# Hybrid decoder layer: attention steps in pairs, first rows ahead of products, three w_out slabs in memory of later values, more bf16 weight copies

### What is the reference?

```python
a = rms_norm(h, norm1_g[l])
z = a @ w_in[l]                                             # (B, S, IN_COLS)
q, k, v, u, sv, gates = jnp.split(z, split_points, axis=-1)
q = apply_rope(rms_norm(q.reshape(bsz, seq, N_ATT_HEADS, 2, ATT_HEAD_DIM), q_norm_g[l]), cos, sin)
k = apply_rope(rms_norm(k.reshape(bsz, seq, N_ATT_HEADS, 2, ATT_HEAD_DIM), k_norm_g[l]), cos, sin)
...
o = diff_attention(q, k, v, lam)     # softmax(q1 k1) v - lam softmax(q2 k2) v, causal
o = rms_norm(o, subln_g[l]) * (1.0 - lam_init)
att_branch = o.reshape(bsz, seq, ATT_WIDTH) @ w_att_out[l]  # (B, S, D)
sgu = spatial_gating(jax.nn.gelu(u, approximate=False), jax.nn.gelu(sv, approximate=False),
                     sgu_norm_g[l], sgu_norm_b[l], sgu_w[l], sgu_b[l])
sgu_branch = sgu @ w_sgu_out[l]                             # (B, S, D)
g_att, g_sgu = jnp.split(jax.nn.sigmoid(gates + b_gate[l]), N_BRANCHES, axis=-1)
h = h + (g_att * att_branch + g_sgu * sgu_branch) @ w_out[l]
c = rms_norm(h, norm2_g[l])
up = causal_dwconv(c @ w_up[l], conv_w[l], conv_b[l])        # (B, S, 2*D_FF)
gate_ff, val_ff = jnp.split(up, 2, axis=-1)
h = h + (jax.nn.gelu(gate_ff, approximate=False) * val_ff) @ w_down[l]
```

### What was edited?

Attention takes two steps at a time: the scores of steps n+2 and n+3 together, once the exponential of step n+1 is done, then the woven gate products of the pair, then the values of steps n and n+1. The weaving of gate products is done by pairs and has no pause between groups. The first row norms: the transposes of rows 0, 1 and 2 come before the first v product, those of row 3 before the second, and the first v slab is requested once row 1 has landed. Three w_out slabs of tile 0 are loaded during its gate slabs into `vv`, in the part that holds values of later tiles, and their column of ones is set again after they are read. Two w_out slabs are copied to bf16 in tile 0; six w_out and four v slabs in tile 1; eight "ga", four "gs" and four w_att_out slabs in tile 2, which tile 3 reads.

```diff
--- before.py
+++ after.py
@@ -26,6 +26,13 @@
 IDENT, ROT, BONES, TRI, ONES = range(5)
 SC_GQA, SC_GQB, SC_GKA, SC_GKB, SC_SUBG, SC_NLAM, SC_EPS, SC_T0, SC_T1, SC_T2 = range(10)
 MERGE_ORDER = (4, 0, 1, 2, 3, 5, 6, 7)
+EARLY = 3
+
+COPIED = ([("wo", b) for b in (3, 4)],
+          [("wo", b) for b in (5, 6, 7, 0, 1, 2)] + [("v", b) for b in range(4)],
+          [("ga", b) for b in (4, 0, 1, 2, 3, 5, 6, 7)] + [("gs", b) for b in range(4, 8)] + [("at", b) for b in (4, 0, 1, 2)],
+          [])
+FIRST_ROWS = ((0, 1, 2), (3,), (), ())
 
 
 class Counts:
@@ -136,7 +143,8 @@
     out_d = nc.dram_tensor("out", [SEQ, D], F32, kind="ExternalOutput").ap()
     h_d = nc.dram_tensor("h_mid", [SEQ, D], F32, kind="Internal").ap()
     wob_d = nc.dram_tensor("w_out_bf", [8, 128, 16 * 256], BF16, kind="Internal").ap()
-    vb_d = nc.dram_tensor("w_v_bf", [4, 128, 16 * 256], BF16, kind="Internal").ap()
+    win_bf_d = nc.dram_tensor("w_in_bf", [INC // 256, 128, 16 * 256], BF16, kind="Internal").ap()
+    wab_d = nc.dram_tensor("w_att_bf", [8, 128, 8 * 256], BF16, kind="Internal").ap()
 
     st = contextlib.ExitStack()
     with st:
@@ -222,17 +230,16 @@
 
         def woven(ti):
 
-            seq = steps(ti)
+            n_pairs = len(steps(ti)) // 2
             todo = [(("gs", ti, j), 16) for j in range(1, 8)] + [(("sg", ti, j), 8) for j in range(8)]
-            each = sum(size for _, size in todo) / len(seq)
-            parts = [[] for _ in seq]
-            ends = [[] for _ in seq]
-            at, done, due, rest_step = 0, 0, 0.0, False
-            for n in range(len(seq)):
+            each = sum(size for _, size in todo) / n_pairs
+            parts = [[] for _ in range(n_pairs)]
+            ends = [[] for _ in range(n_pairs)]
+            at, done, due = 0, 0, 0.0
+            for n in range(n_pairs):
                 due += each
                 take = int(due + 1e-6)
-                if rest_step or at == len(todo) or take < 1:
-                    rest_step = False
+                if at == len(todo) or take < 1:
                     continue
                 key, size = todo[at]
                 take = min(size - done, take)
@@ -241,7 +248,7 @@
                 done += take
                 if done == size:
                     ends[n].append(key)
-                    at, done, rest_step = at + 1, 0, True
+                    at, done = at + 1, 0
             if done:
                 key, size = todo[at]
                 parts[-1].append((key, done, size))
@@ -253,22 +260,42 @@
 
 
         plan = []
+        first_block = {"q": 0, "k": 4, "v": 8, "u": 12, "sv": 16, "ga": 20, "gs": 28}
+
+        def slab_source(nm, ti, b):
+
+            copied = any((nm, b) in COPIED[t] for t in range(NTILE) if t < ti or (t == ti and nm == "wo"))
+            if nm == "wo":
+                return (wob_d if copied else w_out_d)[b]
+            if nm == "at":
+                return (wab_d if copied else w_att_d)[b]
+            return (win_bf_d if copied else w_in_d)[first_block[nm] + b]
+
+        def copy_place(nm, b):
+
+            if nm == "wo":
+                return wob_d[b], w_out_d[b]
+            if nm == "at":
+                return wab_d[b], w_att_d[b]
+            return win_bf_d[first_block[nm] + b], w_in_d[first_block[nm] + b]
+
         for ti in range(NTILE):
-            for nm, base in (("v", 2048), ("q", 0), ("k", 1024), ("sv", 4096), ("u", 3072)):
+            for nm in ("v", "q", "k", "sv", "u"):
                 for b in range(4):
-                    plan.append(((nm, ti, b), vb_d[b] if nm == "v" and ti > 1 else w_in_d[base // 256 + b], 16, 256))
+                    plan.append(((nm, ti, b), slab_source(nm, ti, b), 16, 256))
             for jp in range(4):
-                plan.append((("gs", ti, jp), w_in_d[28 + jp], 16, 256))
+                plan.append((("gs", ti, jp), slab_source("gs", ti, jp), 16, 256))
             for jp in range(4):
                 plan.append((("sg", ti, jp), w_sgu_d[jp], 8, 256))
             for jp in MERGE_ORDER:
-                plan.append((("ga", ti, jp), w_in_d[20 + jp], 16, 256))
+                plan.append((("ga", ti, jp), slab_source("ga", ti, jp), 16, 256))
                 if jp >= 4:
-                    plan.append((("gs", ti, jp), w_in_d[28 + jp], 16, 256))
+                    plan.append((("gs", ti, jp), slab_source("gs", ti, jp), 16, 256))
                     plan.append((("sg", ti, jp), w_sgu_d[jp], 8, 256))
-                plan.append((("at", ti, jp), w_att_d[jp], 8, 256))
+                plan.append((("at", ti, jp), slab_source("at", ti, jp), 8, 256))
             for b in range(8):
-                plan.append((("wo", ti, b), w_out_d[b] if ti == 0 and b > 4 else wob_d[b], 16, 256))
+                if ti or b >= EARLY:
+                    plan.append((("wo", ti, b), slab_source("wo", ti, b), 16, 256))
         for tc in range(2):
             for jj in range(0, NHC, 2):
                 plan.append((("upg", tc, jj), w_up_d[jj // 2], 16, 256))
@@ -279,7 +306,13 @@
                     plan.append((("dn", tc, cb, s), w_down_d[cb][:, 4096 * s:4096 * s + 512 * nk], nk, 512))
         slab_no = {key: n for n, (key, _, _, _) in enumerate(plan)}
 
+        def early_slab(b):
+
+            return vv[:, 130 * 32 * (b + 1):130 * 32 * (b + 1) + 4096]
+
         def wview(key):
+            if key[0] == "wo" and key[1] == 0 and key[2] < EARLY:
+                return early_slab(key[2]).rearrange("p (k n) -> p k n", k=16)
             n = slab_no[key]
             _, _, kd, ncol = plan[n]
             return wr[:, n % NS, 0:kd * ncol].rearrange("p (k n) -> p k n", k=kd)
@@ -338,7 +371,8 @@
             for b in range(4):
                 for c in range(4):
                     if ti == 0 and b == 0:
-                        bank_norm("n1", c)
+                        for n in FIRST_ROWS[c]:
+                            bank_norm("n1", n)
                     banks.turn(("v", ti, b, c))
             for n in range(16):
                 banks.turn(("qk", ti, n))
@@ -375,7 +409,7 @@
                 if j == 0:
                     for b in range(3):
                         banks.put(("acc", ti, hd, b), 4 + b)
-                for key, k0, k1 in parts[n]:
+                for key, k0, k1 in parts[n // 2] if n % 2 else ():
                     if k0 == 0:
                         banks.put(key, 7)
             banks.next = 0
@@ -547,15 +581,15 @@
                 e.wait_ge(*C.at(("read", "v", ti, 3, 2)))
                 e.wait_ge(*C.at(("read", "v", ti, 3, 3)))
                 gate_group(("gs", ti, 0))
-                for n in range(len(seq)):
-                    e.wait_ge(*C.at(("exp", ti, n)))
+                for n in range(0, len(seq), 2):
+                    e.wait_ge(*C.at(("exp", ti, n + 1)))
                     if n + 2 < len(seq):
                         scores(n + 2)
-                    for key, k0, k1 in parts[n]:
+                        scores(n + 3)
+                    for key, k0, k1 in parts[n // 2]:
                         gate_group(key, k0, k1)
-                    if n:
-                        values(n - 1)
-                values(len(seq) - 1)
+                    values(n)
+                    values(n + 1)
                 for key in rest:
                     gate_group(key)
 
@@ -568,7 +602,8 @@
                 for b in range(4):
                     for c in range(4):
                         if ti == 0 and b == 0:
-                            transposes("n1", c)
+                            for n in FIRST_ROWS[c]:
+                                transposes("n1", n)
                         if c == 0:
                             e.wait_ge(*C.at(("slab", ("v", ti, b))))
                         if b == 0:
@@ -667,21 +702,27 @@
 
         def gpsimd_program(e):
             for n, (slab, src, kd, ncol) in enumerate(plan):
-                if n == 1:
-                    e.wait_ge(*C.at(("row", "n1", 3)))
+                if n < 2:
+                    e.wait_ge(*C.at(("row", "n1", 1 + 2 * n)))
                 if n >= NS:
                     e.wait_ge(*C.at(slab_read(plan[n - NS][0])))
-                if slab == ("wo", 0, 0):
-                    e.wait_ge(*C.at(("cast", 4)))
-                if slab == ("wo", 1, 0):
-                    e.wait_ge(*C.at(("cast", 11)))
+                if slab[0] == "wo" and slab[2] == (0 if slab[1] else EARLY) and COPIED[slab[1]]:
+                    e.wait_ge(*C.at(("copied", slab[1]) + COPIED[slab[1]][-1]))
                 e.dma_start(out=wr[:, n % NS, 0:kd * ncol], in_=src).then_inc(*C.up(f"slab{n % NS}", ("slab", slab), 16))
-                if slab[0] in ("gs", "sg") and slab[1] < 2 and slab[2] < 4:
-                    b = slab[2] + (4 if slab[0] == "sg" else 0) + 5 * slab[1]
-                    if b < 8 and (slab[1] or b < 5):
-                        e.dma_start(out=wob_d[b], in_=w_out_d[b]).then_inc(*C.up("bf16_copies", ("cast", b), 16))
-                    elif slab[1] and b < 12:
```

(36 more changed lines are left out.)

### Where does the old version spend its time?

How to read it: one execution, slowest core, us unless ns; L and a number is a source line. 1 busy time by engine, 2 the same in 40 slices (tenths; PEclk the granted TensorE clock), 3 DMA queues, 4 the chain that set the end, 5 groups by cost and what they waited for, 6 DMA issues and landing times.

```text
span 3705.9 us, 54129 instructions; the slowest of 8 cores (3692.1 to 3705.9 us)
## 1 busy us (share of the span) xinstructions
PE 3611.3 (97%) x20872; PEld 1896.8 (51%) x20872; DVE 1427.8 (39%) x2165; ACT 1047.3 (28%) x1493; POOL 207.4 (6%) x392
## 2 busy tenths in 40 slices
PE   7989899999999999999999999999999999999999
PEld 4544666548555485554654444444444444444444
DVE  3562343623435234334334444441115555553001
ACT  2531135511565115674212222220102222221000
POOL 0000000000000000000000000000000000000000
PEclk9999999999999999999999999999999999999999
DMA  9898999999844998429964434456655434434564
GB/s 187 143 149 155 231 156 146 153 159 266 144 79 87 158 268 141 77 41 184 239 140 77 83 69 81 79 104 153 147 120 118 87 69 74 86 69 80 119 126 108
DMA packets 98314, 477.10 MB, mean 129 GB/s; under 512 B 11024, under 2 KB 11280, under 8 KB 54672
## 3 DMA queue, kind: packets, MB, share of 16 engines
q0 software_dynamic: 54720, 369.12, 56.7%
q1 hardware_dynamic: 43344, 104.51, 9.1%
HBM read 770.34 MB, written 46.14 MB: 220 GB/s over the span
## 4 chain that ended last, share of the span: by engine, by line
PE 91%; DMA 5%; ACT 1%; DVE 1%; issue 1%; SPq 0%; DVEq 0%; ACTq 0%; POOLq 0%
PE ps L645 33%; PE ps L475 26%; PE ps L660 16%; PE ps L487 10%; PE ps L536 3%; PE ps L523 2%; DMA sb_wr<-w_in 1%; DMA sb_wr<-w_sgu_out 1%; ACT sb_scr L898 1%; DMA sb_tf<-x 1%; DMA h_mid<-sb_tf 1%; DMA sb_scr<-h_mid 1%; PE ps L455 1%; DMA sb_scr<-x 0%; PE ps L462 0%
## 5 line engine op out<-in xcount | busy, mean ns | idle before, releaser
L645 PE MATMUL ps<-sb_kT,sb_wr 128*128 128x512 bf16 x5632 | 1216.1, 379 | 1.4 <-DVE sb_tf L1199 0.8
L645 PEld LDWEIGHTS ps<-sb_kT,sb_wr 128*128 128x128 bf16 x5632 | 550.9, 98 | 665.9 <-issue 2.1
L475 PE MATMUL ps<-sb_aT,sb_wr 128*128 128x512 bf16 x3584 | 824.2, 379 | 4.3 <-ACT sb_tg L832 2.5
L475 PEld LDWEIGHTS ps<-sb_aT,sb_wr 128*128 128x128 bf16 x3584 | 339.0, 98 | 421.5 <-issue 40.3
L940 ACT ACTIVATE sb_scr<-ps,sb_pp 128x1024 f32<-128x1024 f32 x176 | 212.0, 1204 | 1077.4 <-PE ps L645 1077.4
L1211 DVE SCALAR_TENSOR_TENSOR sb_scr<-ps,sb_pp,sb_scr 128x1023 f32<-128x1023 f32 x176 | 225.8, 1283 | 573.3 <-ACT sb_scr L940 573.3
L898 ACT ACTIVATE sb_scr<-ps 128x1024 bf16<-128x1024 f32 (+1 forms) x320 | 276.7, 896 | 96.1 <-PE ps L523 92.3
L487 PE MATMUL ps<-sb_wr,sb_mg 128*128 128x256 bf16 x2048 | 230.3, 275 | 16.6 <-DVE sb_tf L1199 15.9
L1243 DVE TENSOR_TENSOR sb_tf<-ps,sb_tf 128x512 f32<-128x512 f32 x64 | 44.3, 692 | 522.1 <-PE ps L660 522.1
L487 PE MATMUL ps<-sb_wr,sb_aT 128*128 128x256 bf16 x2048 | 231.2, 276 | 7.8 <-DVE sb_aT L966 7.8
L1217 DVE SCALAR_TENSOR_TENSOR sb_scr<-ps,sb_pp,sb_scr 128x1022 f32<-128x1022 f32 x176 | 225.6, 1282 | 12.9 <-DVE sb_carry L1214 0.4
(11 more groups left out here) (137 smaller groups left out, 2527.8 us busy)
## 6 DMA issues: line engine op xcount, KB each, us to landing
sb_wr<-w_in POOLq DMA_DIRECT2D x136, 1024.0 KB, 10.3
sb_wr<-w_up POOLq DMA_DIRECT2D x88, 1024.0 KB, 9.7
sb_wr<-w_down POOLq DMA_DIRECT2D x40, 1024.0 KB, 9.3
sb_wr<-w_out_bf POOLq DMA_DIRECT2D x29, 1024.0 KB, 9.3
sb_wr<-w_sgu_out POOLq DMA_DIRECT2D x32, 512.0 KB, 9.5
sb_wr<-w_att_out POOLq DMA_DIRECT2D x32, 512.0 KB, 9.5
sb_tf<-x SPq DMA_DIRECT2D x64, 256.0 KB, 9.3
h_mid<-sb_tf SPq DMA_DIRECT2D x64, 256.0 KB, 10.8
```

The source lines that it names most:

```text
L475: ins = e.matmul(bank(key), lhsT=wv[:, kc, half * 128:(half + 1) * 128], rhs=src[:, kc, :], start=(kc == 0), stop=(kc == kd - 1))
L645: ins = e.matmul(bank(key), lhsT=wv[:, kc, (jj % 2) * 128:(jj % 2 + 1) * 128], rhs=cTv[:, kc, 512 * h:512 * h + 512], start=(kc == 0), sto ...
```

### How fast was the old version?

| | before |
|---|---|
| time, three runs | 3,708.65, 4,044.62 and 4,362.20 us |
| profiled execution: its own time | 3,707.49 us |
| its span (slowest core; all cores) | 3,705.9 us (3,692.1 to 3,705.9) |
| PE (TensorE matmul) busy | 3,611.3 us, 97% |
| DVE, ACT busy | 1,427.8 us (39%), 1,047.3 us (28%) |
| chain that ended last | PE 91%, DMA 5%, ACT 1%, DVE 1%, issue 1% |
| TensorE idle before the output projection's products, for the residual add (L487 <- DVE L1199) | 15.9 us in 2 times |
| TensorE idle before scores, for the exponential (L523 <- ACT L898) | 15.6 us in 28 times |
| ScalarE exponentials (L898) | 276.7 us, 320 times |
| DMA share, 1,085 to 1,240 us (tile 2, mostly attention) | 0.52 |
| DMA share, 0 to 185 us | 0.85 to 1.02 |
| TensorE busy, 0 to 50 us | 24.4 us |

### Faster or slower?

Run time went up by 1.5%.

The changed kernel takes 3,770.58 us (median of 5 runs) against 3,714.51 us for the kernel before; the ratio is 1.0146, with a 95% interval of 1.0131 to 1.016. It became slower by about 54 us. Its profiled execution took 3,764.04 us. Of either kernel some executions take up to 18% longer, with the cores of one die, sometimes of both, at a lower granted clock; the ratio is taken from the others.

A forecast was written before the change was run, and what follows sets the result against it. TensorE, busy 97% of 3,707.5 us, was taken as the bound, leaving 94 us idle and switching costs to win. Terms -18 - 10 - 3 + 7 + 3 - 3 = -24 us gave 3,684 us, range 3,645 to 3,715.

The forecast's parts named there:

- the price of the copies: Attention of tiles 1 and 2: ten copies instead of seven cost 7 us more, sixteen in half idle DMA time 3 us more.
- The gain in tile 0's output projection (18 us): Tile 0's output projection: store and load pass during resident slabs' products; 15 us idle and some 3 us lower clock saved.
- The pairs (10 us less): Attention of all tiles: halved switches save about 15 us in tiles 0 to 2, tile 3 loses about 5 us.
- The other half of the term: Attention: scores wait for the pair's second exponential, ScalarE idles about 0.6 us a pair; tile 3 loses about 5 us.
- the gain of 15 us in tiles 0 to 2: Attention of tiles 0 to 2: 192 steps save about 0.1 us each in switches, with slack on ScalarE.
- The first rows ahead of the products: Start of the kernel: first rows ahead, about 3 us less.
- The halved reads of tile 3: Tile 3: halved reads of copied weights give 3 us back.
- The rival named for the slower side: Tiles 1 and 2: gate slabs queue behind copies, ScalarE limits tile 2; together 3,735 us; slower by over 2% had 0.03.
- Its other half: Attention of tile 2: ScalarE's round trip limits this tile too; part of the 3,735 us case, no size of its own.

### Why was the prediction wrong: the price of the copies, and the stall that only moved?

Stretches of a tile are named as follows: the lead runs from the last product of the output projection before it (or the start) to the first score product, the scores from the first to the last score product, the merge from there to the first product of the output projection, and the projection from its first to its last product.

**The main cause.** The prediction was 3,684 us, 24 us faster; the kernel is slower by 1.46%. The cause is the larger number of bf16 copies of weights that GpSimd's DMA queue makes during attention: ten instead of seven in tile 1, sixteen instead of none in tile 2, two behind each slab as long as they last. The later gate slabs for TensorE stand in the same queue behind them, and TensorE waited 68.2 us for slabs instead of 7.1 us. With seven copies in tile 1 and none in tile 2, all else kept, the kernel came down to a ratio of 1.0019 to before from 1.0146. With sixteen copies reduced to eight in tile 2 alone it came to 1.0038, and the scores of tile 2 from 155.6 to 124.1 us. With attention put back to single steps and all copies kept it stayed at 3,758 us.

**The step that failed: the price of the copies.** The prediction put the three further copies of tile 1 at 7 us and the sixteen of tile 2 at 3 us, since it took the DMA engines of tile 2 to be half idle. Against the kernel before with nothing but the attention in pairs, scores and merge of tile 1 grew by 36.9 us (264.8 against 227.9) and those of tile 2 by 40.9 us (295.0 against 254.1): 78 us and not 10.

A bill could have been made from the trace before. The scores of tile 1, with seven copies, kept the DMA engines busy for 97.2 x 1.01 = 98 us; those of tile 2, with the same slabs and no copies, for 128.4 x 0.30 = 39 us. That is an estimate of 8.5 us of all DMA engines for one copy. Twelve of the sixteen copies of tile 2 are of 1,024 KB and four of 512 KB, so they count as fourteen: 119 us, where 90 us were free in the scores. The estimate is some 30 us too much, ten times the 3 us taken. The kernel with eight copies in tile 2 gives nearly the same price: 124.1 x 0.90 less the 124.2 x 0.31 of the kernel without any is 73 us, or 9.2 us a copy. It fits into the 86 us free there, and the scores did not grow. Fourteen at 9.2 us are 129 us, 39 us more than the 90 us, and scores and merge grew by 40.9 us.

In tile 1 there was nothing free: the DMA share was 1.01 before the change. Three further copies cost 36 us there when at most two stood in each of eight places of the queue, and 21 us when two stood in each of the first five; by the estimate of 8.5 us they are 26 us. But room is not all that counts. Seven copies put into the first four places instead of seven cost 20.7 us in tile 1, with the DMA engines only 0.86 busy in its scores. In tile 2 the step from eight to sixteen copies also went from one to two copies behind each slab, and no run tells the share of each.

**After a stall the granted clock was low for a while.** In tile 1's scores TensorE's busy time is about the same as before (91.5 against 91.1 us), although the pairs alone had brought it to 83.1 us, as the granted clock there is 0.86 instead of 1.00. Slab waits of 36.0 us and these 8.4 us make up, within 2 us, the 42.4 us by which the scores grew over the pairs alone. The timeline of the changed kernel in tile 2 shows it product by product: four gate products take 1.04 us at the full 2.4 GHz level, and 1.87 us, the pace of the 1.2 GHz level, after 3.95 us of waiting:

```profile
1135.18 1.04 PE L509 MATMUL ps<-sb_aT,sb_wr 128*128 128x512 bf16 x4
...
1143.89 1.87 PE L509 MATMUL ps<-sb_aT,sb_wr 128*128 128x512 bf16 x4 [3.95 <-DMA sb_wr<-w_in]
```

**The gain in tile 0's output projection (18 us) did not stay.** The prediction took a store of finished residual pieces and a load into their slots, both beside slab loads, as the stall, and held that it would go with three w_out slabs already resident. That was right for the projection itself: it takes 59.7 us instead of 77.3 us, 17.6 us less. But the same store and load now hit the next pieces. The lead of tile 1 grew from 144.0 to 160.0 us, so 1.6 us are left of it. It was 157.4 to 161.9 us in every kernel with the resident slabs, and 144.2 us in the kernel with the pairs alone. In the changed kernel's chain of waits the load for the last pieces takes 28.47 us, beside w_out and w_in slabs that are cast from f32, and TensorE waits 10.9 us at the next tile's first products:

```profile
414.62 15.13 DMA h_mid<-sb_tf
...
429.81 28.47 DMA sb_tf<-x
```

The windows of the changed kernel (length, busy PE, PEld, DVE, ACT, POOL, granted clock, DMA share, GB/s) show the same idle place later than before, with the granted clock at 0.57:

```profile
425.00:445.00 20.00, 18.52 (x170) 16.35 (x168) 1.27 (x3) 0.00 (x0) 1.58 (x3) 1.00 1.02 184
445.00:465.00 20.00, 9.56 (x52) 6.85 (x53) 3.44 (x9) 0.53 (x2) 0.00 (x0) 0.57 0.93 221
```

The queue asks for no slab for 29.57 us where the resident ones are used, and then goes on as before:

```profile
414.33 0.53 POOL L711 DMA_DIRECT2D sb_wr<-w_out  x1 [29.57 <-PE ps L521]
```

So the empty stretch put the stall off and did not remove it. Which of the transfers beside it makes the load slow was not tested: no run has the v slabs of tile 1 in bf16, or the last w_out slabs of tile 0.

**The pairs (10 us less) saved time on TensorE and gave it back in waits for ScalarE.** The prediction took 0.1 us a step for switching between kinds of products. The timeline of the changed kernel agrees: four score products take 0.54 us until the next kind starts, where two took 0.32 us, and sixteen value products 1.00 us, where eight took 0.55 us. That is 0.1 us less for each of the two in a pair, so 0.1 us a step. Over the whole kernel with the pairs alone TensorE's busy time fell by 24.6 us, 0.08 us for each of the 320 steps.

```profile
1131.04 1.07 PE L570 MATMUL ps<-sb_vv,sb_scr 128*128 128x129 bf16 x16
1132.04 0.61 PE L557 MATMUL ps<-sb_qT,sb_kT 64*128 64x512 bf16 x4
1132.58 1.04 PE L509 MATMUL ps<-sb_aT,sb_wr 128*128 128x512 bf16 x4
1133.45 1.07 PE L570 MATMUL ps<-sb_vv,sb_scr 128*128 128x129 bf16 x16
```

Why a switch costs is not settled by these runs. The Trainium skill ("TensorE: Matmul & The Clock Gate", section "The mechanism") states that a weight load overlaps with matmuls in flight only when its row group differs. By the trace this does not give the gap: gates and values both use all 128 rows, and four gate products take 0.87 us until the values start, 0.22 us each, the same pace as inside a long run of them. The extra time shows only where the 64-row scores and the 128-row products meet.

The other half of the term was also of the right size: ScalarE stands still for 0.65 us in each full pair, and a pair takes 2.58 us, 1.94 us of it exponentials.

```profile
1600.74 1.94 ACT L939 ACTIVATE sb_scr<-ps 128x1024 bf16<-128x1024 f32 x2 [0.65 <-PE ps L557]
1603.33 1.94 ACT L939 ACTIVATE sb_scr<-ps 128x1024 bf16<-128x1024 f32 x2 [0.65 <-PE ps L557]
```

Tile 3's scores lost 5.8 us, as forecast (5 us). What failed was the gain of 15 us in tiles 0 to 2, where the prediction took ScalarE to have slack. Over the whole kernel the pairs alone raised TensorE's waits for exponentials from 15.6 to 42.0 us, 26.4 us more, against the 24.6 us of busy time that they saved. In tile 2's scores TensorE was busy 9.9 us less, but waited 12.2 us for exponentials instead of 4.1 us, before and with the pairs alone:

```profile
PE ps L523 <- ACT sb_scr L898: 4.1, 8, 0.8
...
PE ps L522 <- ACT sb_scr L897: 12.2, 25, 1.1
```

With the pairs alone, scores and merge of tile 0 gave 1.2 us and those of tile 2 4.1 us; tile 1 gave 6.7 us in the scores and lost 7.7 us in the merge, where the DMA share was 0.99, TensorE waited 4.5 us for slabs that it had not waited for before, and was busy 3.4 us longer. The mixer as a whole took 6.4 us more, and the time stayed the same (ratio 1.0008, 0.9996 to 1.0019).

**Small terms.** The first rows ahead of the products were put at 3 us; the first scores come 5.2 us earlier with all parts in, between 3.0 and 7.2 us over the kernels that have it. The halved reads of tile 3 were put at 3 us and are worth more: against the pairs alone, its merge is 3.1 us and its output projection 10.3 us shorter, and TensorE no longer waits 8.2 us for the transposes of the first h rows. With eight copies in tile 2 instead of sixteen this gain is kept nearly whole (133.6 and 59.0 us), so the four "gs" and four "at" copies brought next to nothing here. Tile 0's scores are 7.4 us shorter than with the pairs alone, 6.4 us of which are slab waits that are gone; the prediction has no term for that, and which part of the change does it was not tested.

**The rival named for the slower side** was the one that came true in kind: slabs behind copies. Its time, 3,735 us, was still 29 us too low. Its other half, ScalarE as the limit of tile 2 too, did not lengthen that tile: with the pairs and no copies its scores took 124.1 us, 4.3 us less than before.

### What carries over to other kernels?

Before work is added to a DMA queue, make the bill for the very stretch in which it will run: its length times the idle share of the DMA engines, against the work added at the price that the trace shows for the same kind of transfer (here about 9 us of all engines for one copied slab of 1,024 KB). Here eight copies that fitted, one behind each slab, cost the scores nothing, and what did not fit in tile 2 (39 us by that price) came back as 40.9 us more of scores and merge, in waits for the slabs behind it in the same queue and in the low clock after them. Fitting is not enough: seven copies two by two cost 20.7 us more than the same seven one by one, at a DMA share of 0.86. Emptying one place of a full DMA system moved the wait here and did not remove it: look at the next wait of the same chain before a gain is written down. And when steps of a two-engine loop are grouped, add the round trip of the second engine in every tile, also where it is busy for less than the stretch.

### What did the runs show that was not expected?

- Whether v slabs come as bf16 or as f32 decides 11 to 13 us in tiles 2 and 3: with one of four slabs in bf16 their leads took 157.4 and 156.9 us (no copies in tile 2) and 155.0 and 155.1 us (eight), with all four 144.0 to 144.2 us. In the first of these kernels one store of residual pieces (h_mid) in the lead of tile 2 took 41.72 us, and TensorE waited 11.7 us for rows that came late.
- In tile 1 of the kernel before, all four v slabs are f32 and the lead takes 144.0 us all the same, with the stall in the projection ahead of it. Why the slabs cost nothing there and 11 to 13 us in later tiles was not settled; that the 15.4 us stall of before gives the queue time to catch up is only an argument.
- A w_sgu_out slab of 512 KB took 71.3 us from issue to landing behind sixteen copies in tile 2, and 5.2 us with none; four slabs requested ahead do not cover that.
